# Indexer score matmuls of even and odd heads issued in turn, in one step, into two banks

## What was changed

The units of block 0 are listed even, odd, even, odd, where before three even units came ahead of three odd ones. TensorE issues two units in every second step, one matmul of the even unit and one of the odd unit in turn, and waits for all earlier Relus ahead of them instead of all but the last. The steps in which ScalarE and VectorE take up a unit stay as they are.

```diff
-        IDX_UNITS = [(0, list(range(e + 6 * u, min(e + 6 * u + 6, HI), 2))) for e in range(2) for u in range(3)] \
+        IDX_UNITS = [(0, list(range(e + 6 * u, min(e + 6 * u + 6, HI), 2))) for u in range(3) for e in range(2)] \
             + [(1, [h]) for h in range(HI)]
...
                 u = g - IDX_AT
-                if 0 <= u < len(IDX_UNITS):
+                if 0 <= u < len(IDX_UNITS) and u % 2 == 0:
                     b, heads = IDX_UNITS[u]
                     nk = TM - P if b == 0 else TM
                     if u == 0:
                         pe.wait_ge(qi_kept, 2)
-                    if u >= 2:
-                        pe.wait_ge(idx_relu, u - 1)
-                    for x, h in enumerate(heads):
-                        rows = slice((h % 2) * DI, (h % 2) * DI + DI)
-                        ins = pe.matmul(ps[6 + u % 2][:, x * nk:(x + 1) * nk], qit[rows, h // 2, b * P:(b + 1) * P],
-                                        kit[rows, 0:nk], start=True, stop=True)
-                    ins.then_inc(idx_prod, 1)
+                    else:
+                        pe.wait_ge(idx_relu, u)
+                    for x in range(len(heads)):
+                        for e in range(2):
+                            h = IDX_UNITS[u + e][1][x]
+                            rows = slice(e * DI, e * DI + DI)
+                            ins = pe.matmul(ps[6 + e][:, x * nk:(x + 1) * nk], qit[rows, h // 2, b * P:(b + 1) * P],
+                                            kit[rows, 0:nk], start=True, stop=True)
+                            if x == len(heads) - 1:
+                                ins.then_inc(idx_prod, 1)
```

## The computation

```python
H_IDX, D_IDX, Q_BLOCK = 16, 64, 128
def block(i):                                   # one block of 128 queries
    idx_logits = jnp.einsum('bqhd,bsd->bqhs', qib, ki32)
    score = jnp.einsum('bqhs,bqh->bqs', jax.nn.relu(idx_logits), wib)
    score = jnp.where(admissible[None], score, -jnp.inf)
    _, sel = lax.top_k(score, topk)             # topk = 64
    ...
```

## Where the time went without the edit

| | |
|---|---|
| time, median of 3 runs | 2346.93 us |
| span of the profiled execution | 2345.0 us |
| TensorE (PE) busy | 2311.1 us (99%) |
| VectorE (DVE) busy | 1344.0 us (57%) |
| ScalarE (ACT) busy | 1009.2 us (43%) |
| mean granted TensorE clock | 0.997 of full speed |
| chain that ended last, by engine | PE 94%, DVE 4%, ACT 1%, issue 1% |
| score matmuls (L1980) | 64 records, median 388 ns, from 112.5 to 216.3 us |
| ScalarE's Relu waiting for them, 111 to 220 us | 38.4 us in 13 waits |

### Profiler output for the unedited kernel

One profiled execution on the slowest core, in us unless ns is written; L12 is line 12 of the kernel. 1 busy time (PEld: TensorE's weight loads), 2 busy tenths in 40 slices (PEclk: granted clock), 3 DMA queues, 4 the chain that ended last, 5 costly groups with the idle time before them and its releaser, 6 DMA issues.

```text
span 2345.0 us, 27560 instructions
## 1 busy us (share of the span) xinstructions
PE 2311.1 (99%) x10342; PEld 1824.3 (78%) x10342; DVE 1344.0 (57%) x1813; ACT 1009.2 (43%) x1325; POOL 397.9 (17%) x652
## 2 busy tenths in 40 slices
PE   7999999999999999999999999999999999999999
PEld 5766777678887877778877888888888888888887
DVE  4676555495967464576656654655444545544444
ACT  5444554324344433645543334445444444444443
POOL 3777878870000000000000000000000000000000
PEclk9999999999999999999999999999999999999999
DMA  7544555334446754555444555555556555555553
GB/s 225 171 128 128 173 170 172 118 118 129 159 144 194 249 168 144 162 162 162 150 147 170 166 189 186 196 180 179 190 170 196 190 185 179 187 184 183 190 185 126
DMA packets 183055, 398.94 MB, mean 170 GB/s; under 512 B 9607, under 2 KB 10882, under 8 KB 176672
## 3 DMA queue, kind: packets, MB, share of 16 engines
q1 hardware_dynamic: 178144, 386.69, 49.8%
q0 software_dynamic: 2784, 7.66, 1.3%
q10 hardware_dynamic: 2032, 3.29, 0.5%
HBM read 395.50 MB, written 2.10 MB: 170 GB/s over the span
## 4 chain that ended last, share of the span: by engine, by line
PE 94%; DVE 4%; ACT 1%; issue 1%; DMA 0%; ACTq 0%; SPq 0%; DVEq 0%
PE ps L1859 29%; PE ps L1861 28%; PE ps L1860 28%; PE ps L2088 1%; DVE w_lo L1156 1%; PE ps L1890 1%; PE ps L2362 1%; PE ps L2348 1%; PE ps L2220 1%; PE ps L1980 1%; PE ps L1937 0%; PE ps L2408 0%; PE ps L2022 0%; DMA xm<-meta_tokens 0%; ACT w_hi L666 0%
## 5 line engine op out<-in xcount | busy, mean ns | idle before, releaser
L1156 DVE TENSOR_TENSOR w_lo<-raw,w_hi 128x1024 fp32r<-128x1024 f32 x720 | 884.5, 1239 | 737.7 <-ACT w_hi L666 733.4
L666 ACT ACTIVATE w_hi<-raw 128x1024 fp32r<-128x1024 f32 x720 | 751.2, 1057 | 733.3 <-PE ps L1861 727.2
L1859 PE MATMUL ps<-w_hi,h_hi 128*128 128x512 f32 x1696 | 683.7, 403 | 7.6 <-DVE w_lo L1156 6.7
L1861 PE MATMUL ps<-w_hi,h_lo 128*128 128x512 f32 x1696 | 670.0, 395 | 0.0
L1860 PE MATMUL ps<-w_lo,h_hi 128*128 128x512 f32 x1696 | 667.9, 394 | 0.0
L1859 PEld LDWEIGHTS ps<-w_hi,h_hi 128*128 128x128 f32 x1696 | 311.2, 183 | 92.6 <-DVE w_lo L1156 8.9
L1861 PEld LDWEIGHTS ps<-w_hi,h_lo 128*128 128x128 f32 x1696 | 310.6, 183 | 83.4
L1860 PEld LDWEIGHTS ps<-w_lo,h_hi 128*128 128x128 f32 x1696 | 311.3, 184 | 79.4 <-issue 1.4
L1859 PE MATMUL ps<-w_hi,x1t 128*128 128x512 f32 x672 | 273.3, 407 | 5.3 <-DVE w_lo L1156 5.3
L1860 PE MATMUL ps<-w_lo,x1t 128*128 128x512 f32 x672 | 266.2, 396 | 0.0
L1861 PE MATMUL ps<-w_hi,x1t 128*128 128x512 f32 x672 | 266.1, 396 | 0.0
(11 more groups left out here) (431 smaller groups left out, 1990.8 us busy)
## 6 DMA issues: line engine op xcount, KB each, us to landing
raw<-w_in SPq DMA_DIRECT2D x164, 1024.0 KB, 5.2
raw<-w_ffn_gate SPq DMA_DIRECT2D x44, 1024.0 KB, 5.1
raw<-w_ffn_up SPq DMA_DIRECT2D x44, 1024.0 KB, 5.2
raw<-w_ffn_down SPq DMA_DIRECT2D x44, 1024.0 KB, 4.8
raw<-w_out SPq DMA_DIRECT2D x32, 1024.0 KB, 5.0
raw<-w_branch SPq DMA_DIRECT2D x16, 1024.0 KB, 5.0
raw<-w_br_hyena SPq DMA_DIRECT2D x8, 1024.0 KB, 5.0
raw<-w_br_attn SPq DMA_DIRECT2D x8, 1024.0 KB, 5.0
```

The costliest lines, as they stand in the source:

```text
L666: act.activation(w_hi[:, h % 4, :, 0:width], raw[:, h // 2, 2 * (h % 2):2 * (h % 2) + 2, 0:width], ACT.Copy).then_inc(split_hi, 1)
L1156: dve.tensor_tensor(w_lo[:, h % 4, :, 0:width], raw[:, h // 2, 2 * (h % 2):2 * (h % 2) + 2, 0:width], w_hi[:, h % 4, :, 0:width].bitcast(F ...
L1859: pe.matmul(dst, hi, w_h, start=first, stop=False)
L1861: return pe.matmul(dst, lo, w_h, start=False, stop=last)
```

## Measured

The kernel needs nearly the same time, 0.25% less.

The changed kernel takes 2342.88 us (median of 19 runs, 2340.27 to 2346.04) against 2348.95 us before (19 runs, 2346.45 to 2349.72): 6.07 us less, ratio 0.9975 with a 95% interval of 0.9969 to 0.9982.

The account below looks back on a forecast made before the run. TensorE was taken to bound this stretch. Fewer interruptions (4.3 us) and overlap (1.9 and 1.6 us) give up to 7.8 us less; with some lost, likeliest 6 us, so 2341 us, range 2337 to 2345.5 us.

Parts of the forecast that it names:

- An interruption costs 0.39 us whatever it holds, and 11 fewer save 4.3 us.: Score units of both blocks: each inserted group interrupts TensorE's products for about 0.39 us; 22 to 11 saves 4.3 us.
- Only the second record of a head runs beside the first of the next; 3.5 us.: Neighbouring heads on different array rows: one record of each overlaps, 1.9 us in block 1, 1.6 us in block 0.
- Some is lost in block 0, where VectorE's `w_lo` sets the end of a wait; 1.8 us in all.: After block 0's units: its saving (1.2 + 1.6 us) may only lengthen TensorE's 2.6 us wait for VectorE.
- The stricter wait for both banks costs little.: Ahead of each pair: the odd unit's Relu can follow the even one's two steps before the next pair; little expected.
- The slower side, 2358 us: At 10 later pairs TensorE waits about 1.5 us for the second Relu, 15 us against 4.3 saved; slower: chance 0.05.

## Looking back

### Why the prediction was right in its time, and what cancelled

The forecast was 2341 us, 6 us less, in a range of 2337 to 2345.5 us; measured were 2342.88 us and 6.07 us less. That 6 us came out is in part luck, since two sizes were missed in opposite directions. The main cause: the two heads of a pair, in array rows 0 to 63 and 64 to 127, run side by side and share one interruption of the product stream, so 11 of 22 units became free. That is a raw saving of 10.05 us, of which 4.27 us arrive in the traced execution between the first score matmul and the first key transpose. Most of what arrives comes from block 1: with its pairs alone the kernel took 2342.41 us (0.9979 of before), with block 0's alone 2346.21 us (0.9993, an interval that holds 1); that stretch took 109.88 and 114.97 us, against 115.45 us before and 111.18 us in the changed kernel.

- *An interruption costs 0.39 us whatever it holds, and 11 fewer save 4.3 us.* Right. With both heads of a pair on the same rows a pair of block 1 cost 1.31 us, against 2 x 0.86 us in two steps: 0.41 us per merged interruption.
- *Only the second record of a head runs beside the first of the next; 3.5 us.* Wrong: this step was sized too small. In two halves of the array the pair costs 0.86 us, exactly what one head cost, and six heads of block 0 cost 1.14 us as three did. The overlap is complete and worth 10.05 - 4.3 = 5.75 us. The Trainium skill, in TensorEngine Tiling (Array Packing), section Tiling Modes, states that "Different tiles can execute LdWeights and Matmul in parallel"; the trace agrees, 12 records in the 0.93 us that six took.
- *Some is lost in block 0, where VectorE's `w_lo` sets the end of a wait; 1.8 us in all.* Right in the mechanism, too small in size. The products behind the wait start 22.80 us after the first score matmul in both kernels, so all 3.17 us of block 0 are lost. With block 0's pairs alone they start after 22.31 us, 0.5 us sooner. With VectorE relieved of some 6 us of query scaling and rotation there, 3.08 of them arrive.
- *Not foreseen: a slower clock behind that wait.* TensorE stood idle 2.21 and 3.36 us in place of 2.58 us, and the granted clock from 132 to 144 us was 0.72 in place of 0.86; from the restart to the next score matmul this cost 1.1 us (5.42 against 4.31 us) in the traced execution. How much of it belongs to the change stays open: with block 0's pairs alone, behind waits of 1.74 and 1.78 us, the same step took 4.48 us, with block 1's pairs alone, behind 2.40 us, 2.99 us at a clock of 1.00.
- *Not foreseen: the same limit again near the end of block 1's units*, where VectorE scales and rotates the keys. TensorE waits twice there, 1.1 us in the changed kernel. This is not the pairs' doing alone: the kernel before with VectorE relieved of the query work, which gets there earlier without any pair, waits too and loses 1.3 us (the last section has what goes with it). In the changed kernel with the key work left out as well, no product waits for `w_lo` any more and the saving in the stretch is an estimated 9.6 us.
- *The stricter wait for both banks costs little.* Right: no score matmul waits for a Relu in the trace, and with VectorE's query and key work both left out the raw saving is nearly whole although that wait is still there. The slower side, 2358 us, did not come.

So a gain taken 2.2 us too small and a loss taken about 3.9 us too small stand in one sum; for the profiled execution it gives 4.4 us. What stays open is the rest of the way to the 6.07 us of the medians. In code that did not change, the profiled execution is 2.0 us later ahead of the scores and loses 1.6 us behind them, all of it between 900 and 938 us, where the granted clock of 900 to 915 us was 0.77 in place of 0.89. The kernel before with VectorE relieved of the query work has 0.77 there as well, without pairs. Executions of the changed kernel at a mean granted clock of 0.998 took 2340.44 to 2341.75 us, at 0.995 2343.58 to 2346.04 us. Whether the change moves those odds was not tried.

### What to carry to other kernels

Matmuls that contract over 64 rows are worth issuing in turn on the two halves of the array into two banks: here the second one was free (0.86 us for two as for one). Whether it takes two banks was not tried. Read what an inserted group costs from the starts of the work around it, and ask for each stretch whether the engine that feeds TensorE can come earlier too; where it cannot, the saving turns into a wait, and the clock behind it may be lower, as in the trace here (0.72 against 0.86). Two kernels in which part of that engine's work is left out, one with the change and one without, tell such a swallowed gain from one that never was.

### What the runs showed of the hardware that was not expected

The idle time shown before a product understates its wait: 0.28 us shown, 0.55 us lost between starts.

VectorE's scaling of four key heads took half the time where GpSimd ran no tensor operation. Timeline of VectorE before:

```profile
203.41 2.00 DVE L1253 SCALAR_TENSOR_TENSOR ka<-ka,rs,g_k 128x128 f32<-128x128 f32 x4
...
209.56 1.13 DVE L1253 SCALAR_TENSOR_TENSOR ka<-ka,rs,g_k 128x128 f32<-128x128 f32 x4
```

and after:

```profile
207.71 2.16 DVE L1253 SCALAR_TENSOR_TENSOR ka<-ka,rs,g_k 128x128 f32<-128x128 f32 x4
```

GpSimd's chain of tensor operations in the timeline before ends ahead of the fast group:

```profile
208.10 0.46 POOL L642 TENSOR_TENSOR feat_sum<-total,lost 128x128 f32<-128x128 f32 x1
```

and after goes on through the slow one:

```profile
206.78 1.32 POOL L642 TENSOR_TENSOR lost<-total,shift 128x128 f32<-128x128 f32 x1
...
210.34 0.46 POOL L642 TENSOR_TENSOR feat_sum<-total,lost 128x128 f32<-128x128 f32 x1
```

The Trainium skill, in SBUF — State Buffer, section SBUF: two separate sides, describes a port pair that VectorE's operations with two SBUF inputs and GpSimd's operations that read SBUF take one at a time, the loser standing still. The trace agrees, 1.13 against 2.16 us for the same four operations. The late waits go with the slow scaling. In seven traces VectorE scales the second group of key heads in full. Late waits stand in the four in which this took 2.05 to 2.17 us: the changed kernel, block 1's pairs alone, and both kernels with the query work left out. They are missing in the three in which it took 1.13 to 1.34 us: the kernel before, block 0's pairs alone, and both matmuls of a pair on the same rows. In the four, GpSimd's tensor operations run on past the scaling; in the three, they end ahead of it or within its first 0.4 us. In the four the scaling starts 84.5 to 93.2 us after the first score matmul, in the three 95.0 to 97.0 us. So it is likely that work which reaches this place earlier meets GpSimd still busy; no kernel with GpSimd's work moved was run.
